# The shared expert's turning and down products move from the seventh octet to the fifth

## The chip, the core and the metric

The program runs on one core of one Trainium2 chip. The core has five engines that run side by side: TensorE (PE, with its weight loads PEld), VectorE (DVE), ScalarE (ACT), GpSimd (POOL) and SyncE (SP, which here issues nearly all DMAs). Sixteen DMA engines move the data. The metric is the device time of one execution in microseconds. The kernel before takes 1185.26 us, the median of three runs between 1184.73 and 1186.56 us.

## The reference

Two layers of a decoder trunk over 256 tokens of width 1024, all in float32. Each layer mixes tokens (sliding-window attention with sinks in layer 1, differential attention in layer 2, memory cross-attention in both), normalises, and then runs a mixture of experts: 64 routed experts of hidden width 256, the best 8 for each token, and one shared expert for all tokens.

```
h = jax.nn.silu(xb @ w_gate[e]) * (xb @ w_up[e])
return h @ w_down[e]
...
shared = (jax.nn.silu(xt @ ws_gate) * (xt @ ws_up)) @ ws_down
return (routed + shared).reshape(B, S, D)
```

The change touches the last of these only: where in the row of routed experts the product `(...) @ ws_down` of the shared expert is computed.

## The kernel before, in words

The 64 experts of a layer are worked off in 32 pairs, pair by pair, and four pairs are an octet, so that there are eight octets, numbered 0 to 7. For each octet the tokens of its eight experts are gathered into `xg` by products with one-hot matrices (`gather`, line 848). For each pair, one `unit`, PE computes gate (line 1301) and up (line 1328), adds the outputs of an earlier pair onto the sums (line 1372), turns its hidden activations (line 1337) and computes the down product of the pair before it (line 1364). The last unit of an octet has the gather of the next octet ahead of that down product. The sums of all experts lie in four PSUM banks (`sums`), which stay open through the whole layer.

The weights of a pair are three DMAs of 2048 KB: gate, up and down. The store holds two pairs. SP issues each DMA as soon as PE is through with what lay there: gate two pairs ahead when PE has finished `gate` (semaphore `gated`), up when it has finished `up` (`hidden`), and down when it has finished `down` (`down_done`). SP goes through these waits in program order: gate, up, down, gate, up, down. One pair, number 16, is an exception: the kept pair. Its six matrices are loaded before the loop into buffers that are free by then (`home`, `lnrow`, `xT`, `x`, `memT`), so its place in the store is free for the pair two further on. It is the first pair of octet 4, the fifth octet.

The shared expert's hidden activations are computed before the loop. Still to be done in the loop are the turning of them (`shared_turn`, PE transposes at line 1187 into a part of the gate bank, and an ACT copy into `hsT`), and eight products with `ws_down` (`shared_down`, line 1196). `unit(..., shared=j)` adds them to the four units of one octet: a turning to unit 0, a turning and two products to unit 1, four products to unit 2, two products to unit 3. They stand behind `turn_h` and ahead of the gather and of the down product.

PE's code for a layer is written as octet 0, a loop over octets 1 to 3, octet 4, a loop over octet 5 alone, octet 6 with the shared work, octet 7. ACT's is octet 0, a loop over 1 to 5, octet 6, octet 7. DVE and SP have no part in the shared work and don't change. Each layer is written out once with this structure.

Of the kernel before, what the change touches and what calls it, by code (L numbers as in the profile page):

```python
# [52 lines left out]
OCT_PAIRS = OCTET // 2  # L53
OCTETS = NE // OCTET
RES_PAIR = 16
RES_STEP = RES_PAIR // UNROLL
RES_OCTET = RES_PAIR // OCT_PAIRS
SHARED_OCTET = OCTETS - 2
FIRST_PIECES = 4
HEADS_EARLY, HEADS_LATE = slice(0, 10), slice(10, 12)  # L60
MASKED = -1.0e32
# [17 lines left out]
def build_trunk(nc, x_in, xT_in, memT_in, w_in_a, sinks, w_in_b, lambda_qk, subln_g, w_mem_kv, w_out, ln_g, ln_b,  # L79
# [60 lines left out]
    with ExitStack() as ctx:  # L140
# [5 lines left out]
        def sem(name):  # L146
            if name not in named:
                named[name] = ctx.enter_context(nc.semaphore(name))
            return named[name]
# [673 lines left out]
        def _(pe):  # L823
# [34 lines left out]
            for l in range(DEPTH):  # L858
# [370 lines left out]
                def s_(name):  # L1229
                    return sem(f"{name}_{l}")  # L1230
# [31 lines left out]
                def turn_back(U, e, b):  # L1262

                    pe.wait_ge(s_("hot_ready"), U + 1)
                    pe.wait_ge(s_("back_ready"), U + 1)
                    pe.wait_ge(s_("gcol_ready"), U + 1)
                    hots = hot_tile[b][:].rearrange("p t s -> p (t s)")
                    product(banks[1][:, 128:140], [(hots, gparts[:, :, bass.ds(e, 2), :].rearrange("p t e i -> p t (e i)"))])
                    pe.transpose(banks[1][:, 0:64].bitcast(BF16), hots, ident_bf[:]).then_inc(s_("hot_used"), 1)  # L1269
# [12 lines left out]
                def gate(U, O, j, rs, kept, place):  # L1282
                    b, first = j % 2, place == 0
                    pe.wait_ge(s_(f"gate_landed{2 * b}"), rs * 16 + 16)
                    if place == 1:
                        pe.wait_ge(sem("gate_apart"), (l + 1) * 16)
                    if place in (2, 3):
                        pe.wait_ge(sem(f"gate_first{b}"), (l + 1) * 16)
                    for e in range(2):
                        if kept:  # L1290
                            pe.wait_ge(sem(f"kept_0{e}"), (l + 1) * 16)
                    w = [gate_view(b, e) for e in range(2)]
                    if kept:
                        w = [resident_view(0, e) for e in range(2)]
                    for k in range(KT):
                        if j == 0 and k == 0 and first:
                            chunk_out(O, 3)
                        if j == 0:
                            chunk_out(O, k)
                        for e in range(2):  # L1300
                            last = pe.matmul(gate_bank[slots_of(e), 0:HID], xg[:, k, slots_of(2 * j + e)], w[e][:, k, :],  # L1301
                                             start=(k == 0), stop=(k == KT - 1))
                        if place < 2 and k == KT // 2 - 1:
                            last.then_inc(s_("half_gated"), 1)
                    last.then_inc(s_("gated"), 1)
# [98 lines left out]
                def scatter(U, b):  # L1404
                    pe.wait_ge(s_("y_parted"), 2 * U + 2)
                    for half in range(2):
                        scatter_half(half, b)

                def unit(r, o, j, place=OCT_PAIRS, last=False, kept=False, kept_before=False, shared=None):
                    O = r * OCTETS + o  # L1410
                    U = O * OCT_PAIRS + j
                    b = j % 2
                    rs = 2 * O + j // 2
                    if shared in (1, 2):
                        pe.wait_ge(sem(f"shared_hT_{l}"), r * TT + (shared + 1))
                    gate(U, O, j, rs, kept, place)
                    if place == 0:
                        pe.wait_ge(sem("const"), CONSTS + (GATE_STEPS + 1) * l + GATE_STEPS)
                        turn_back(r * PAIRS, 0, 0)
                    if last:  # L1420
                        scatter(U - 2, j - 2)
                        down(U - 1, 1 - b, 2 * O + (j - 1) // 2, O + 1, U + 1, False, False)
                        up(U, j, rs, kept, r, place, by_halves=True)
                        scatter(U - 1, j - 1)
                        turn_h(U)
                        down_last(r, U, b)
                        return
                    up(U, j, rs, kept, r, place)
                    if place > 1:
                        scatter(U - 2, (j - 2) % OCT_PAIRS)  # L1430
                    turn_back(U + 1, OCTET * o + 2 * j + 2, 1 - b)
                    if place == 1:
                        down(U - 1, 1 - b, 2 * O, O + 1, U + 2, False, False)
                    turn_h(U)
                    if shared in (0, 1):
                        shared_turn(shared, r)
                    for q in ((), (0,), (1, 2), (3,))[shared or 0]:
                        shared_down(q, r)
                    ahead = j == OCT_PAIRS - 1
                    if ahead:  # L1440
                        gather(O + 1, U + 2)
                    if place > 1:
                        down(U - 1, 1 - b, 2 * O + (j - 1) // 2, O + 1 + ahead, U + 2, kept_before, place == 2)

                pe.wait_ge(sem("xlo"), XLO * l + 1)
                with pe.Fori(0, rounds) as r:
                    gather(r * OCTETS, None, first_gather_bank)
                    for j in range(OCT_PAIRS):
                        unit(r, 0, j, place=j)
                    with pe.Fori(1, RES_OCTET) as o:  # L1450
                        for j in range(OCT_PAIRS):
                            unit(r, o, j)
                    for j in range(OCT_PAIRS):
                        unit(r, RES_OCTET, j, kept=(j == 0), kept_before=(j == 1))
                    with pe.Fori(RES_OCTET + 1, SHARED_OCTET) as o:
                        for j in range(OCT_PAIRS):
                            unit(r, o, j)
                    for j in range(OCT_PAIRS):
                        unit(r, SHARED_OCTET, j, shared=j)
                    for j in range(OCT_PAIRS):  # L1460
                        unit(r, OCTETS - 1, j, last=(j == OCT_PAIRS - 1))
                    pe.wait_ge(s_("y_parted"), r * (2 * PAIRS) + (2 * PAIRS - 1))
                    scatter_half(0, OCT_PAIRS - 1)
                    pe.wait_ge(s_("y_first"), r * (2 * PAIRS) + 2 * PAIRS)
                    scatter_end(0)
                    pe.wait_ge(s_("y_parted"), r * (2 * PAIRS) + 2 * PAIRS)
                    scatter_end(1).then_inc(s_("rounded"), 1)
# [23 lines left out]
        def _(act):  # L1491
# [22 lines left out]
            for l in range(DEPTH):  # L1514
# [168 lines left out]
                def unit(r, o, j, first=False, last=False, shared=None):  # L1683
                    O = r * OCTETS + o
                    U = O * OCT_PAIRS + j
                    silu(U)
                    if last:
                        y_out(U - 1, (j - 1) % OCT_PAIRS)
                        hT_out(U, j % 2)
                        y_end(r, U)  # L1690
                        return
                    back_out(U + 1, (j + 1) % OCT_PAIRS)
                    hT_out(U, j % 2)
                    if shared in (0, 1):
                        shared_out(shared, r)
                    if j == OCT_PAIRS - 1:
                        gathered(O + 1)
                    if not first:
                        y_out(U - 1, (j - 1) % OCT_PAIRS)
# [7 lines left out]
                with act.Fori(0, rounds) as r:  # L1707
                    gathered(r * OCTETS, first_gather_bank)
                    back_out(r * PAIRS, 0)
                    for j in range(OCT_PAIRS):  # L1710
                        unit(r, 0, j, first=(j == 0))
                    with act.Fori(1, SHARED_OCTET) as o:
                        for j in range(OCT_PAIRS):
                            unit(r, o, j)
                    for j in range(OCT_PAIRS):
                        unit(r, SHARED_OCTET, j, shared=j)
                    for j in range(OCT_PAIRS):
                        unit(r, OCTETS - 1, j, last=(j == OCT_PAIRS - 1))
                act.activation(lamv[:, 7:8], eps[:], ACT.Sqrt)
# [413 lines left out]
```

## Time and profile before

| | |
|---|---|
| median of 3 runs | 1185.26 us |
| span of the profiled execution | 1183.3 us |
| PE busy | 1149.2 us (97%) |
| DVE, ACT, POOL busy | 347.2, 300.0, 56.4 us |
| DMA | 449.12 MB, mean 380 GB/s |

The span runs from the first to the last instruction; the 1.96 us by which the median is longer lie around it, and no other time of the profiled execution is given. Busy shares are of the span. The page divides the span into 40 slices of 29.6 us each; the digits there are tenths. A row of the PE timeline says when a run of alike instructions starts, how long it takes, its line and shapes, and in brackets how long PE was idle before it and what ended this.

### The profile page before, as it was taken

What the parts mean: (1) busy time and instruction counts of PE and PEld (TensorE: products, weight loads), DVE (VectorE), ACT (ScalarE), POOL (GpSimd) and SP (SyncE); (2) the same over time, 40 slices, a digit from 0 to 9 for tenths busy, and PEclk for the clock granted to TensorE, in tenths of its full rate; (3) what the DMA queues carried; (4) which work ended last, traced back from release to release, by engine and by line L of the source; (5) the groups of instructions that cost most, each with busy time, mean ns of one, the idle gap of its engine ahead of it and who ended that gap; (6) DMA issues with size and microseconds to landing.
All of it is one profiled execution on the core that took longest, in us unless ns stands there. A gap on an engine that the chain in (4) does not pass through costs nothing.

```text
span 1183.3 us, 22174 instructions
## 1 busy us (share of the span) xinstructions
PE 1149.2 (97%) x8846; PEld 688.0 (58%) x8846; DVE 347.2 (29%) x912; ACT 300.0 (25%) x713; POOL 56.4 (5%) x100
## 2 busy tenths in 40 slices
PE   9999999999999999999999999999999899999995
PEld 6865755555555555554787647555555555555552
DVE  0445522222122212121523557221222222121224
ACT  1454222212122212121214533122221212221222
POOL 1431100000001000000011001000000010000000
PEclk9999999999999999999999999999999999999998
DMA  9945999999999999999990558999999999999995
GB/s 375 418 161 185 349 418 426 428 428 428 429 428 421 429 426 427 426 426 418 406 364 2 230 233 343 408 426 426 429 429 428 428 423 427 426 426 428 428 423 204
DMA packets 42732, 449.12 MB, mean 380 GB/s; under 512 B 4512, under 2 KB 4896, under 8 KB 14240
## 3 DMA queue, kind: packets, MB, share of 16 engines
q1 hardware_dynamic: 41648, 443.30, 89.8%
q10 hardware_dynamic: 1008, 4.73, 1.0%
q8 instruction: 57, 0.93, 0.3%
q14 instruction: 19, 0.16, 0.0%
HBM read 446.96 MB, written 1.05 MB: 379 GB/s over the span
## 4 chain that ended last, share of the span: by engine, by line
PE 85%; DMA 9%; DVE 3%; ACT 1%; issue 1%; DVEq 0%; SPq 0%; ACTq 0%
PE bank L1301 18%; PE bank L1328 17%; PE bank L1364 17%; PE bank L848 7%; PE bank L867 6%; PE bank L1372 5%; PE bank L906 4%; DMA store<-in_w_gate 4%; DMA store<-in_w_down 3%; DMA store<-in_w_in_b 2%; PE bank L1337 2%; PE bank L1196 1%; PE bank L1066 1%; PE bank L1077 1%; ACT work L1498 1%
## 5 line engine op out<-in xcount | busy, mean ns | idle before, releaser
L1301 PE MATMUL bank<-store,work 128*64 128x256 f32 x1984 | 227.8, 382 | 5.3 <-DMA store<-in_w_gate 5.3
L1328 PE MATMUL bank<-store,work 128*64 128x256 f32 x1952 | 225.3, 379 | 6.2 <-issue 6.2
L1364 PE MATMUL bank<-store,work 128*32 128x512 f32 x1888 | 218.4, 595 | 3.1 <-ACT work L1498 2.9
L1301 PEld LDWEIGHTS bank<-store,work 128*64 128x64 f32 x1984 | 137.0, 137 | 116.1 <-issue 41.1
L1328 PEld LDWEIGHTS bank<-store,work 128*64 128x64 f32 x1952 | 145.0, 137 | 75.7 <-issue 11.6
L2030 DVE SCALAR_TENSOR_TENSOR yhalf<-bank,gcol,yhalf 128x512 fp32r<-128x512 f32 x124 | 92.9, 751 | 219.1 <-ACT yhalf L1664 219.1
L2022 DVE TENSOR_TENSOR work<-work,bank 128x256 f32<-128x256 f32 x64 | 27.0, 422 | 346.9 <-PE bank L1328 346.9
L1664 ACT ACTIVATE yhalf<-bank,gcol 128x512 fp32r<-128x512 f32 x124 | 85.1, 688 | 172.1 <-PE bank L1364 172.1
L1364 PEld LDWEIGHTS bank<-store,work 128*32 128x32 f32 x1888 | 56.1, 109 | 122.4 <-issue 110.7
L1498 ACT ACTIVATE work<-bank 128x512 f32<-128x512 f32 (+4 forms) x177 | 78.0, 441 | 105.8 <-PE bank L848 47.3
L1498 ACT ACTIVATE back<-bank 128x128 fp32r<-128x128 bf16 x64 | 17.8, 278 | 282.0 <-PE bank L1269 282.0
L867 PE MATMUL bank<-xT,store 128*128 128x256 f32 x352 | 77.9, 380 | 0.7 <-DMA store<-in_w_in_b 0.7
L1372 PE MATMUL bank<-yhalf,back 64*128 64x512 f32 x504 | 75.7, 418 | 0.0
L1742 DVE COPY work<-bank 128x512 f32<-128x512 f32 (+3 forms) x77 | 51.5, 672 | 70.8 <-PE bank L848 41.2
L867 PEld LDWEIGHTS bank<-xT,store 128*128 128x128 f32 x352 | 66.2, 190 | 10.4 <-DMA store<-in_w_in_b 1.1
L1654 ACT ACTIVATE work<-bank 128x256 f32<-128x256 f32 x64 | 24.6, 385 | 184.3 <-PE bank L1301 184.3
L848 PE MATMUL bank<-hot,xhalf 128*128 128x256 f32 x512 | 69.4, 290 | 1.0 <-DVE xhalf L1895 0.9
L848 PEld LDWEIGHTS bank<-hot,xhalf 128*128 128x128 f32 x512 | 64.0, 189 | 4.6 <-issue 2.1
L1372 PEld LDWEIGHTS bank<-yhalf,back 64*128 64x128 f32 x504 | 42.4, 184 | 30.1 <-issue 23.8
L906 PE MATMUL bank<-store,work 128*128 128x512 f32 x128 | 57.8, 594 | 0.0
L906 PEld LDWEIGHTS bank<-store,work 128*128 128x128 f32 x128 | 23.2, 190 | 23.4 <-issue 23.1
L819 POOL TENSOR_TENSOR x<-xhalf 128x1024 f32<-128x1024 f32 x4 | 9.6, 2426 | 475.3 <-PE bank L1364 475.3
(185 smaller groups left out, 822.7 us busy)
## 6 DMA issues: line engine op xcount, KB each, us to landing
store<-in_w_down SPq DMA_DIRECT2D x56, 2048.0 KB, 17.7
store<-in_w_gate SPq DMA_DIRECT2D x56, 2048.0 KB, 17.7
store<-in_w_up SPq DMA_DIRECT2D x52, 2048.0 KB, 19.2
store<-in_w_up SPq DMA_DIRECT2D x18, 1024.0 KB, 10.5
store<-in_w_gate SPq DMA_DIRECT2D x12, 1024.0 KB, 8.5
store<-in_w_in_b SPq DMA_DIRECT2D x3, 3072.0 KB, 22.4
store<-in_w_out SPq DMA_DIRECT2D x4, 2048.0 KB, 14.2
store<-in_w_down SPq DMA_DIRECT2D x6, 1024.0 KB, 11.7
```

The lines of the kernel that those rows point to most:

```text
L848: last = pe.matmul(dst, a, b, start=(n == 0), stop=(n == len(pairs) - 1))
L867: mm = pe.matmul(bank_at(g)[:, c * 256:(c + 1) * 256], w[:, k, c0 + c * P:c0 + (c + 1) * P], moving[:, k, :], start=(k == 0), stop=(k == K ...
L906: last = pe.matmul(bank_at(g)[:], mixT[:, c, t * P:(t + 1) * P], item_view((l, f"out{half}"), 512)[:, c, :], start=start, stop=(done == KT))
L1301: last = pe.matmul(gate_bank[slots_of(e), 0:HID], xg[:, k, slots_of(2 * j + e)], w[e][:, k, :], start=(k == 0), stop=(k == KT - 1))
L1328: last = pe.matmul(up_bank[slots_of(e), 0:HID], xg[:, k, slots_of(2 * j + e)], w[e][:, k, :], start=(k == 0), stop=(k == KT - 1))
L1364: last = pe.matmul(yb[half][rows_of(t, e), :], hT[b][:, f, slots_of(e, t)], w[e][:, f, half * 512:half * 512 + 512], start=(f == 0), stop= ...
L1372: pe.matmul(sums[2 * t + half][:], back[b][rows_of(t), :], yhalf[rows_of(t), n, half * 512:half * 512 + 512], start=False, stop=False)
L1498: return act.activation(dst, src, ACT.Copy)
L1664: act.activation(yhalf[:, 0, half * 512:half * 512 + 512], yb[half][:], ACT.Copy, scale=gcol[:, j:j + 1])\
L1742: return dve.tensor_copy(dst, src)
L2022: dve.tensor_tensor(hidrow, sg, up_bank[:, 0:HID], ALU.mult).then_inc(s_("h_ready"), 1)
L2030: dve.scalar_tensor_tensor(out=yhalf[:, 1, part], in0=yb[half][:], scalar=gcol[:, j:j + 1], in1=yhalf[:, 0, part].bitcast(F32), op0=ALU.mu ...
```

## The change

The octet with the shared work is now octet 4, the one with the kept pair. The octets behind it, 5 and 6, are one loop on PE and on ACT. No instruction of the computation is added or dropped; the code on PE is one octet per layer shorter, that on ACT one octet per layer longer.

```diff
-RES_OCTET = RES_PAIR // OCT_PAIRS
-SHARED_OCTET = OCTETS - 2
+MID_OCTET = RES_PAIR // OCT_PAIRS
...
-                    with pe.Fori(1, RES_OCTET) as o:
+                    with pe.Fori(1, MID_OCTET) as o:
                         for j in range(OCT_PAIRS):
                             unit(r, o, j)
                     for j in range(OCT_PAIRS):
-                        unit(r, RES_OCTET, j, kept=(j == 0), kept_before=(j == 1))
-                    with pe.Fori(RES_OCTET + 1, SHARED_OCTET) as o:
+                        unit(r, MID_OCTET, j, kept=(j == 0), kept_before=(j == 1), shared=j)
+                    with pe.Fori(MID_OCTET + 1, OCTETS - 1) as o:
                         for j in range(OCT_PAIRS):
                             unit(r, o, j)
-                    for j in range(OCT_PAIRS):
-                        unit(r, SHARED_OCTET, j, shared=j)
                     for j in range(OCT_PAIRS):
                         unit(r, OCTETS - 1, j, last=(j == OCT_PAIRS - 1))
...
-                    with act.Fori(1, SHARED_OCTET) as o:
+                    with act.Fori(1, MID_OCTET) as o:
                         for j in range(OCT_PAIRS):
                             unit(r, o, j)
                     for j in range(OCT_PAIRS):
-                        unit(r, SHARED_OCTET, j, shared=j)
+                        unit(r, MID_OCTET, j, shared=j)
+                    with act.Fori(MID_OCTET + 1, OCTETS - 1) as o:
+                        for j in range(OCT_PAIRS):
+                            unit(r, o, j)
```

PE, layer 1, octet 4, from the end of the kept pair's unit 0 to the end of unit 1, before. `work` holds the activations, `acc` the shared down weights, `route` the turned shared activations, `x` and `memT` the kept pair's down weights.

```order
L1337 MATMUL bank<-ident,work 128x128 x2
L1344 ISA
L1356 ISA
L1364 MATMUL bank<-store,work 32x512 x16
L1301 MATMUL bank<-store,work 64x256 x16
L1328 MATMUL bank<-store,work 64x256 x16
L1405 ISA
L1372 MATMUL bank<-yhalf,back_55 128x512 x8
```

The same place in the changed kernel (its line numbers are one lower):

```order
L1336 MATMUL bank<-ident,work 128x128 x2
L1183 REGISTER_ALU
L1184 ISA
L1186 MATMUL bank<-ident,work 128x128 x2
L1343 ISA
L1355 ISA
L1363 MATMUL bank<-store,work 32x512 x16
L1414 REGISTER_ALU
L1300 MATMUL bank<-store,work 64x256 x16
L1327 MATMUL bank<-store,work 64x256 x16
L1404 ISA
L1371 MATMUL bank<-yhalf,back_55 128x512 x8
```

The turning stands ahead of the down product whose end releases a DMA of down weights; two units further on, eight products in all have come in ahead of such down products in the same way.

PE, layer 1, the end of unit 2 and unit 3 of the written octet 6, before:

```order
L1196 MATMUL bank<-acc,route 128x512 x4
L1364 MATMUL bank<-store,work 32x512 x16
L1301 MATMUL bank<-store,work 64x256 x16
L1328 MATMUL bank<-store,work 64x256 x16
L1405 ISA
L1372 MATMUL bank<-yhalf,back_53 128x512 x8
L848 MATMUL bank<-gparts,hot_tile_56 128x12
L1269 MATMUL bank<-ident_bf,hot_tile_56 128x128
L1337 MATMUL bank<-ident,work 128x128 x2
L1196 MATMUL bank<-acc,route 128x512 x2
```

In the changed kernel octet 6 is the second pass of the loop, and the body of that loop has in the same place:

```order
L1363 MATMUL bank<-store,work 32x512 x16
L1300 MATMUL bank<-store,work 64x256 x16
L1327 MATMUL bank<-store,work 64x256 x16
L1404 ISA
L1371 MATMUL bank<-yhalf,back_53 128x512 x8
L847 MATMUL bank<-gparts,hot_tile_56 128x12
L1268 MATMUL bank<-ident_bf,hot_tile_56 128x128
L1336 MATMUL bank<-ident,work 128x128 x2
```

The products with `acc` are gone from there; nothing else moved.

## Rows read from the trace of the kernel before

**Rows 1.** The page: busy time, and transfer rate in 40 slices.

```profile
PE 1149.2 (97%) x8846; PEld 688.0 (58%) x8846; DVE 347.2 (29%) x912; ACT 300.0 (25%) x713; POOL 56.4 (5%) x100
...
GB/s 375 418 161 185 349 418 426 428 428 428 429 428 421 429 426 427 426 426 418 406 364 2 230 233 343 408 426 426 429 429 428 428 423 427 426 426 428 428 423 204
```

**Rows 2.** Chain of waits, 520 to 600: start, length, what.

```profile
539.83 18.76 DMA store<-in_w_down
558.63 3.64 PE bank L1364 x32
...
572.07 24.57 DMA store<-in_w_in_b
```

**Rows 3.** PE timeline, octet 7 of both layers: start, length, line, [idle before].

```profile
543.96 3.67 PE L1328 MATMUL bank<-store,work 128*64 128x256 f32 x32 [0.65 <-issue]
...
553.69 3.67 PE L1301 MATMUL bank<-store,work 128*64 128x256 f32 x32 [0.88 <-DMA store<-in_w_gate]
...
1151.22 3.67 PE L1301 MATMUL bank<-store,work 128*64 128x256 f32 x32 [0.88 <-DMA store<-in_w_gate]
```

**Rows 4.** PE timeline, layer 1: first down product behind three gathers; last shared products.

```profile
397.84 3.64 PE L1364 MATMUL bank<-store,work 128*32 128x512 f32 x32 [0.21 <-ACT work L1498]
...
451.10 3.64 PE L1364 MATMUL bank<-store,work 128*32 128x512 f32 x32 [0.21 <-ACT work L1498]
...
505.58 1.88 PE L1196 MATMUL bank<-acc,route 128*128 128x512 f32 x4
...
511.58 3.64 PE L1364 MATMUL bank<-store,work 128*32 128x512 f32 x32 [0.20 <-ACT work L1498]
```

**Rows 5.** SP timeline, layer 1: DMA issues of octet 4, and one of octet 7.

```profile
385.20 0.33 SPq L464 DMA_DIRECT2D store<-in_w_down  x1
...
392.15 0.33 SPq L464 DMA_DIRECT2D store<-in_w_up  x1
401.66 0.33 SPq L464 DMA_DIRECT2D store<-in_w_down  x1
...
531.12 0.33 SPq L464 DMA_DIRECT2D store<-in_w_gate  x1
```

**Rows 6.** SP timeline, layer 2: the same places.

```profile
990.32 0.33 SPq L464 DMA_DIRECT2D store<-in_w_up  x1
999.83 0.33 SPq L464 DMA_DIRECT2D store<-in_w_down  x1
...
1129.28 0.33 SPq L464 DMA_DIRECT2D store<-in_w_gate  x1
```

**Rows 7.** DMA view of windows 392:393, 401:402, 529:533: size, us from issue to landing.

```profile
store<-in_w_up SPq DMA_DIRECT2D x1, 2048.0 KB, 18.0
...
store<-in_w_down SPq DMA_DIRECT2D x1, 2048.0 KB, 13.4
...
store<-in_w_gate SPq DMA_DIRECT2D x1, 2048.0 KB, 22.5
```

**Rows 8.** The same of windows 990:991, 999:1000.5, 1129:1130, in layer 2.

```profile
store<-in_w_up SPq DMA_DIRECT2D x1, 2048.0 KB, 16.6
...
store<-in_w_down SPq DMA_DIRECT2D x1, 2048.0 KB, 12.3
...
store<-in_w_gate SPq DMA_DIRECT2D x1, 2048.0 KB, 21.9
```

**Rows 9.** The same of window 703:704, where no other transfer is under way.

```profile
store<-in_w_gate SPq DMA_DIRECT2D x1, 2048.0 KB, 7.4
```

**Rows 10.** Stages: us, PE, PEld, DVE, ACT, POOL busy, PEclk, DMA share, GB/s.

```profile
235.30:353.00 117.70, 112.66 (x982) 64.33 (x976) 26.95 (x61) 25.25 (x50) 0.00 (x0) 1.00 1.01 429
```

**Rows 11.** DMA queues, code blocks: windows 225:353, 447:507, 507:554: packets, MB, share.

```profile
q14 instruction: 1, 0.01, 0.0%
...
q8 instruction: 4, 0.07, 0.4%
...
q8 instruction: 4, 0.07, 0.6%
```

## The prediction

> **What bounds the kernel now.** I read the page first: PE is busy 97% of the span, and yet the transfer rate is 420 to 430 GB/s in nearly every slice of the two expert stages [rows 1]. So both are near a limit, and the busy shares don't say which one sets the end. The chain of waits does, at the end of octet 7: it goes through a DMA of down weights that is issued at 539.83 and lands 18.76 us later, at 558.59, and PE's down product starts at 558.63, with the landing [rows 2]. PE's own timeline shows the same before that: idle 0.65 us ahead of an up product, and 0.88 us ahead of a gate product, released by its weights; in layer 2 again 0.88 us [rows 3]. The reader is to see in the issue and landing rows that this is a queue: the gate weights issued at 531.12 land 22.5 us later, at 553.6, which is the 553.69 at which PE starts on them [rows 3, 5, 7]. One transfer of 2048 KB takes 2.097 MB / 429 GB/s = 4.89 us at the rate of the full stretch [rows 10], so four or five are always in line. Hence PE waits for the stream of weights at the end of both layers; and at the start of layer 2 it waits for the same stream again, 24.57 us in the chain for `in_w_in_b` [rows 2]. What counts is how much this stream is ahead or late there.
>
> **What the change moves on PE.** In octet 6 of before, the first down product behind the gather comes 511.58 - 451.10 = 60.48 us after that of the octet before; a plain octet takes 451.10 - 397.84 = 53.26 us [rows 4]. The shared work thus costs 7.2 us of PE, turnings and waits for ACT's copy included. In layer 2 I take the same. After the change octet 4 is longer by 7.2 us and octet 6 shorter by 7.2 us. Everything in octet 7 is asked for at the same time as before, so as to PE alone the change costs 0. DVE and POOL have only this shift. ACT issues its two copies of `route` two octets earlier, and waits for PE all through these octets; I cost that at 0, and its cover is the idle time that ACT has in each unit (it is busy 25% of the span [rows 1]).
>
> **What it moves in the stream.** SP's DMAs of octet 4 are issued when PE lets go of a buffer, so they are late by what PE has done of the shared work by then. Nothing is issued past such a wait, since SP keeps its order: behind a waiting down transfer stand the next gate and up. The last down product of octet 4 stands behind all of the shared work and the gather, so its transfer, issued at 401.66 before [rows 5], is issued at 401.66 + 7.2 = 408.9. The transfer ahead of it, up weights issued at 392.15, lands 18.0 us later, at 410.2 [rows 5, 7]. It is late too in issue (by 7.2 less the last two products, 1.88 us on PE [rows 4], that is by some 5.4, so at 397.6), but not in landing, as it still stands in line: the landings are 4.89 apart, and the one before it lands at 405.3. The same holds for the down transfer of 385.20, which comes at 390.7 and, alone, would land at 398.1, where before it landed at 410.2 - 2 x 4.89 = 400.4. So the line stays full up to 410.2, and then the late down transfer has come only 1.3 us ahead of that. This isn't enough: a transfer that finds no other takes 7.4 us from issue to the landing of its last part [rows 9], 2.5 us more than 4.89. It lands at 408.9 + 7.4 = 416.3; before, at 401.66 + 13.4 = 415.1 [rows 5, 7]. **Layer 1: 1.2 us late.** In layer 2 the line is shorter at the same place: the up transfer lands at 990.32 + 16.6 = 1006.9, the down transfer before at 999.83 + 12.3 = 1012.1, and after at 999.83 + 7.2 + 7.4 = 1014.4 (on before's clock) [rows 6, 8]. **Layer 2: 2.3 us late.** For the following issues the line is full again: gate is issued 3.6 us behind that down transfer, which itself takes 4.89 us to move.
>
> The price of the empty line is bounded from both sides. From below: if a transfer that comes 1.3 us ahead still follows without a gap, layer 1 loses nothing, and in layer 2, where it comes at 1007.0 against 1006.9, only its start, 2.5 us at most, and at least 0.1. From above: the whole start, 2.5 us, in each layer, 5.0 us. I take 1.2 and 2.3, since the row of the idle line is the nearest there is.
>
> The Trainium skill gives that start as a fixed 2.0 us beside bytes at 436 GB/s ("DMA: Bandwidth & Descriptors", section "Anatomy of one DMA — SWDGE (gpsimd) path", a fit for DMAs issued from GpSimd). The trace has 7.4 us where this rule gives 6.8; by the rule the sum would be 1.2 us lower, near 1186.6. The row decides [rows 9].
>
> **What it gives back.** From the landing at 415.1 to the one at 553.6 in octet 7 are 138.5 us for 28 transfers, whose rate alone would need 28 x 4.89 = 136.9: 1.6 us too many. In layer 2 it is 1151.2 - 1012.1 = 139.1, so 2.2 too many [rows 5 to 8]. What else moves there are blocks of code of 16 KB: four in octet 6 and four in octet 7 [rows 11], none in 128 us of a loop, where only one small block of the other queue stands [rows 11], and there the rate is 429 [rows 10]. A block delays one of the sixteen DMA engines, and a transfer has landed only when the slowest engine is through. In the changed kernel octet 6 runs code that is there already, so four blocks a layer go. But one block that hits an engine which is level with the others costs nearly all of its delay, some 1.4 us by my estimate (1.6 and 2.2 us are what the slowest engine took from eleven or twelve of them, and it can't have been hit by many). So I leave 1.4 in both layers and give back 0.2 in layer 1 and 0.8 in layer 2. The bounds: 0 given back, or all of it, 3.8 us.
>
> **Sum.** Layer 1: + 1.2 - 0.2 = + 1.0. Layer 2: + 2.3 - 0.8 = + 1.5. Both stand on the path, as PE already waits at the end of each layer, and at the start of layer 2 for the same stream. Against the profiled span: 1183.3 + 2.5 = 1185.8 us; with the 1.96 us between the span and the median of the runs, 1187.8 us, 0.21% slower. What a measurement of this kernel can tell from no change is about 0.2%, 2.4 us.
>
> **Rivals.**
> (a) *The line doesn't run dry in effect*, or what it loses is given back by the missing blocks. For it speaks that in layer 1 the late transfer comes before the last part of the one ahead has landed; against it layer 2, where it comes after it. The sum is then between - 0.5 and + 1.5: 1185.5 us.
> (b) *The stream gains*: the blocks of octet 6 cost more than the dry spot. It needs the start hidden, that is under 1 us of the 2.5, and the 1.6 and 2.2 us of excess mostly gone. PE can then use what it waits now in octet 7, 0.65 + 0.88 in layer 1 and 0.88 in layer 2 [rows 3]: 2.4 us less, 1182.9 us. This ends on the faster side. It begins to decide when the late transfer's start costs less than 1.0 us on average in a layer.
> (c) *The dry spot costs its full start* and the engines hit by code are the late ones: + 2.5 a layer and nothing given back: 1190.3 us. For it speaks layer 2, where the issue is no earlier than the last landing.
> (d) *The loop over octets 5 and 6 costs a jump back.* By the rows a loop of this length runs at full rate without code transfers [rows 10, 11]. Should PE have to load its code again, each layer would pay at least one start of 2.5 and one block of 1 us (four blocks are 0.4% of 16 engines over 60 us): 2 x 3.5 us beside the sum, 1194.8 us. The Trainium skill says that a taken branch to a target outside the fetched window forces a load before execution goes on ("Runtime: NRT & Kernel Launch", section "Instruction fetch mechanics"); this loop's body is as long as that of octets 1 to 3, which shows no such load.
>
> **How the numbers follow.** Forecast (+ 1.6 to + 4.0): 0.46. (a) 0.33. (b) 0.07. (c) 0.12. (d) 0.02. The forecast's own range, 1186.9 to 1189.3, is cut by the 0.2% bound at 1187.6: some three fifths of it lie above. Slower: 0.6 x 0.46 + 0.12 + 0.02 + a little of (a) = 0.45. Faster: (b) and a twentieth part of (a), 0.07. Same: 0.48. The predicted time is the likeliest's, 1187.8; the range 1184.6 to 1190.0 takes in (a) and most of (c).
>
> **What would show it.** In the changed profile: the down transfer behind octet 4's gather issued some 7.2 us later than 401.66, landing 7.4 us after its issue, and the one in layer 2 likewise; a dip of the rate near 410 and near 1009; PE's idle time in octet 7 longer by 1.0 and 1.5 us in sum, released by weights; no blocks of code in octet 6. The prediction is wrong if that down transfer lands at its old time, if PE's waits in octet 7 don't grow, or if octet 4 isn't longer by as much as octet 6 is shorter.

## The result, and the profile after

The changed kernel takes 1190.08 us, the median of five runs between 1189.76 and 1190.52. The kernel before, run beside it, takes 1185.73 us (five runs, 1184.73 to 1186.56). The ratio is 1.0036 with a 95% interval of 1.0025 to 1.0047: it is slower by 4.35 us, or 0.37%. The forecast was 2.5 us slower; its sign held, its size was too small. It was worked out from a before of 1185.26 us, and the ratio puts the changed kernel at 1189.5 us on that scale, 0.5 us inside the range; the median 1190.08 itself lies 0.08 us above it. Three far slower executions (2362.18 us of kernel 1 and 2361.13 us of kernel 6 below, 4300.88 us of the kernel before) enter no ratio, and without them the medians of kernels 1 and 6 are 1192.04 and 1185.98 us.

The page of the changed kernel: the span; busy time; the rate in 40 slices of 29.7 us; the queue of PE's code (packets, MB, share).

```profile
span 1188.2 us, 22210 instructions
...
PE 1149.6 (97%) x8846; PEld 688.3 (58%) x8846; DVE 347.1 (29%) x912; ACT 300.1 (25%) x713; POOL 56.4 (5%) x100
...
GB/s 371 417 162 190 350 412 425 428 429 427 429 427 415 377 426 430 427 429 419 420 370 1 229 232 351 402 422 429 427 429 428 429 418 402 405 427 429 427 426 221
...
q8 instruction: 49, 0.80, 0.3%
```

No engine has more to do than before, to within 0.4 us [rows 1]; the span is 4.9 us longer. What differs is the rate in slice 14, 377 GB/s where 429 stood, and in slices 34 and 35, 402 and 405 where 427 and 426 stood [rows 1]. These are the ends of octet 4 of the two layers. The windows show it more sharply (us, busy PE, PEld, DVE, ACT, POOL, granted clock, DMA share, GB/s):

```profile
386.00:405.00 19.00, 19.00 (x145) 11.13 (x144) 3.90 (x9) 4.22 (x8) 0.00 (x0) 1.00 1.00 417
405.00:412.00 7.00, 6.78 (x62) 3.15 (x63) 2.87 (x5) 1.98 (x3) 0.00 (x0) 1.00 0.66 239
...
409.00:409.70 0.70, 0.70 (x10) 0.20 (x4) 0.37 (x1) 0.09 (x1) 0.00 (x0) 1.00 0.06 23
...
412.00:420.00 8.00, 8.00 (x76) 4.47 (x76) 1.29 (x4) 1.05 (x3) 0.00 (x0) 1.00 0.99 420
420.00:459.00 39.00, 38.95 (x344) 22.68 (x334) 8.99 (x22) 9.55 (x19) 0.00 (x0) 1.00 1.01 428
...
1008.00:1012.00 4.00, 4.00 (x40) 1.86 (x34) 1.70 (x3) 1.38 (x2) 0.00 (x0) 1.00 0.51 135
```

From 405 to 412 the DMA engines are busy for 0.66 of the time: 0.34 x 7 = 2.4 us of transfer are missing. From 1008 to 1012 it is 0.49 x 4 = 2.0 us. In the same windows of before the share is 0.99 and 1.00. PE works on nearly all the while. It is the stream of weights that stood still, and only for these moments.

The issues of SP around that place, in both layers:

```profile
398.62 0.33 SPq L463 DMA_DIRECT2D store<-in_w_up  x1
409.73 0.33 SPq L463 DMA_DIRECT2D store<-in_w_down  x1
413.35 0.33 SPq L463 DMA_DIRECT2D store<-in_w_gate  x1
...
1010.06 0.33 SPq L463 DMA_DIRECT2D store<-in_w_down  x1
1013.70 0.34 SPq L463 DMA_DIRECT2D store<-in_w_gate  x1
```

The DMA view of windows 398:399, 409:411 and 531.5:532.5, then 1010:1010.5 and 1132:1133 (size, us from issue to landing):

```profile
store<-in_w_up SPq DMA_DIRECT2D x1, 2048.0 KB, 12.2
...
store<-in_w_down SPq DMA_DIRECT2D x1, 2048.0 KB, 8.5
...
store<-in_w_gate SPq DMA_DIRECT2D x1, 2048.0 KB, 23.9
...
store<-in_w_down SPq DMA_DIRECT2D x1, 2048.0 KB, 7.6
...
store<-in_w_gate SPq DMA_DIRECT2D x1, 2048.0 KB, 23.7
```

The up weights land at 398.62 + 12.2 = 410.8. The down transfer is issued at 409.73, 1.1 us before that, and lands at 418.2. A plain transfer would have landed 4.89 us behind the one before it, at 415.7. In octet 7, PE meets what this left behind:

```profile
541.22 3.67 PE L1300 MATMUL bank<-store,work 128*64 128x256 f32 x32 [0.65 <-DMA store<-in_w_gate]
...
546.15 3.67 PE L1327 MATMUL bank<-store,work 128*64 128x256 f32 x32 [1.26 <-issue]
...
555.88 3.67 PE L1300 MATMUL bank<-store,work 128*64 128x256 f32 x32 [0.86 <-DMA store<-in_w_gate]
...
1156.07 3.67 PE L1300 MATMUL bank<-store,work 128*64 128x256 f32 x32 [0.90 <-DMA store<-in_w_gate]
```

In layer 1 these are three waits where there were two, 2.77 us in all where they were 1.53 [rows 3]. In layer 2 there are three as well, 0.48 + 1.26 + 0.90 = 2.64 us, where before had one of 0.88 us in its octet 7. And the chain of waits at the seam of the layers (start, length, what):

```profile
540.69 20.05 DMA store<-in_w_down
560.78 3.64 PE bank L1363 x32
...
574.23 25.12 DMA store<-in_w_in_b
599.39 0.70 PE bank L866 x2
```

It is the chain of before with the same links [rows 2], later by 2.15 us at the down product, and its link of `in_w_in_b` is 0.55 us longer.

### The profile page after: what moved, and what is told of

It reads as the page before. It is cut to its first block, busy times and chain, and to the rows that moved or that the text cites. A ratio compares the mean times of both kernels' runs of the same rounds, so it can differ in the third digit from the quotient of the medians.

```text
span 1188.2 us, 22210 instructions
## 1 busy us (share of the span) xinstructions
PE 1149.6 (97%) x8846; PEld 688.3 (58%) x8846; DVE 347.1 (29%) x912; ACT 300.1 (25%) x713; POOL 56.4 (5%) x100
## 3 DMA queue, kind: packets, MB, share of 16 engines
q10 hardware_dynamic: 1008, 4.73, 1.0%
## 4 chain that ended last, share of the span: by engine, by line
PE 84%; DMA 10%; DVE 3%; ACT 1%; issue 1%; DVEq 0%; SPq 0%; ACTq 0%
PE bank L1300 18%; PE bank L1327 17%; PE bank L1363 17%; PE bank L847 7%; PE bank L866 6%; PE bank L1371 5%; PE bank L905 4%; DMA store<-in_w_gate 4%; DMA store<-in_w_down 3%; DMA store<-in_w_in_b 2%; PE bank L1336 2%; PE bank L1195 1%; PE bank L1065 1%; PE bank L1076 1%; ACT work L1495 1%
```

## Experiments

All stand beside runs of the kernel before. "Landing" is issue plus the DMA view's time from issue to landing. The clocks of two traces are shifted against each other by what came earlier, so times of different traces are compared from issue to landing, or with that shift taken off. The trace of the changed kernel is already 0.84 us behind before's ahead of octet 4 of layer 1, where nothing differs, and 2.99 us behind ahead of octet 4 of layer 2. For a kernel below, the shift is read at the issue of 348.39 us in layer 1 and of 946.58 us in layer 2 (times of before). In the expectations, L is the theory of the line that runs dry behind octet 4's gather.

**1. The loop or the place?** The changed kernel with octet 6 written out behind the loop, as in the kernel before; the work stays in octet 4.

```diff
-                    with pe.Fori(MID_OCTET + 1, OCTETS - 1) as o:
+                    with pe.Fori(MID_OCTET + 1, OCTETS - 2) as o:
                         for j in range(OCT_PAIRS):
                             unit(r, o, j)
+                    for j in range(OCT_PAIRS):
+                        unit(r, OCTETS - 2, j)
```

> The changed kernel with PE's octet 6 written out again behind a loop over octet 5 alone, as before the change; the shared work stays in octet 4. Theory L (the late down transfer behind octet 4's gather finds the line of transfers empty): that transfer is still issued about 8 us later than before and restarts the line; four blocks of code a layer come back, so nothing is faster than the changed kernel: 1190 to 1193 us. Rival C (it is the new loop over octets 5 and 6, or the other code layout, that costs): back to the time before, 1185 to 1187 us.

Measured: 1192.13 us, ratio 1.0051 (1.0038 to 1.0064), some 2 us above the changed kernel. The code is back, in octet 6 (window 460:506) and in the whole program:

```profile
q8 instruction: 3, 0.05, 0.4%
...
q8 instruction: 57, 0.93, 0.3%
```

The expectation of 1190 to 1193 us held. So the loop over octets 5 and 6 is not what costs; written code costs more. The eight blocks that went (57 to 49) were worth some 2 us, so without their going the place of the work would have cost about 6. The intervals of the two ratios overlap, so the 2 us are a median and not a sharp figure.

**2. The same work one octet later.** The kernel before, with the shared work in octet 5 and a loop over octet 6 alone.

```diff
-SHARED_OCTET = OCTETS - 2
+SHARED_OCTET = OCTETS - 3
...
-                    with pe.Fori(RES_OCTET + 1, SHARED_OCTET) as o:
+                    for j in range(OCT_PAIRS):
+                        unit(r, SHARED_OCTET, j, shared=j)
+                    with pe.Fori(SHARED_OCTET + 1, OCTETS - 1) as o:
...
```

> The kernel before with the shared work in octet 5 (written out) and octet 6 as a loop of one pass; as much code as before. Theory L: behind octet 5's gather the line before was 14 us long (issue at 454.93, the transfer ahead of it lands at 468.9), so 7.2 us of delay leave 6.8 us and it never runs dry: 1185 to 1187 us, no difference from before. Rival E (work that is earlier in the layer delays all issues from there on, wherever it stands): about half of the 4.4 us of the change or more, 1187.5 to 1190 us.

Measured: 1185.87 us, ratio 1.0001 (0.9992 to 1.0009). The expected 1185 to 1187 us held. The down transfer behind the gather of octet 5 is issued 7.2 us later than in before (462.09 against 454.93), as late as the one of octet 4 in the changed kernel. Its issue and landing (window 462:463):

```profile
462.09 0.33 SPq L464 DMA_DIRECT2D store<-in_w_down  x1
...
store<-in_w_down SPq DMA_DIRECT2D x1, 2048.0 KB, 11.3
```

At 11.3 us to the landing it found others in line, and it lands at 473.4, no later than before's (454.93 + 18.9 = 473.8). The same 7.2 us of PE work and the same delay cost nothing here, so it is the place of the work that matters: before has 13.4 us from issue to landing behind octet 4's gather [rows 7] and 18.9 us behind octet 5's. That the line is short there because the kept pair's weights aren't in the stream fits the order of the issues, but no run moved that pair, so this part is argued and not shown.

**3. The down product ahead of the shared products.** The changed kernel, so that the down transfer needn't wait for them.

```diff
-                    for q in ((), (0,), (1, 2), (3,))[shared or 0]:
-                        shared_down(q, r)
...
+                    for q in ((), (0,), (1, 2), (3,))[shared or 0]:
+                        shared_down(q, r)
```

> The changed kernel with the shared products (not the turnings) behind the down product of their unit instead of ahead of it and of the gather. PE does the same work in the octet, but the late transfer is issued about 1.8 us sooner (7.2 - 1.8 = 5.4 us late). Theory L: the dry spot shrinks by up to 1.8 us a layer, of which the missing double hits of code blocks take some back: 1186.5 to 1188.5 us. Rival C (code layout): no change, 1190 us. Rival P (PE is simply longer in the way in octet 4): no change, 1190 us.

Measured: 1189.81 us, ratio 1.0035 (1.0022 to 1.0048). The expected 1186.5 to 1188.5 us was missed: nothing was won over the changed kernel that can be measured. The issues, and the landings of windows 407:408 and 413:414:

```profile
407.62 0.33 SPq L463 DMA_DIRECT2D store<-in_w_down  x1
413.16 0.33 SPq L463 DMA_DIRECT2D store<-in_w_gate  x1
...
store<-in_w_down SPq DMA_DIRECT2D x1, 2048.0 KB, 8.3
...
store<-in_w_gate SPq DMA_DIRECT2D x1, 2048.0 KB, 9.7
```

The down transfer is issued 6.0 us later than before's (with the shift of 0.08 us; 5.4 were expected) and lands at 415.9, only 0.9 us later. But the gate transfer behind it now has the last shared products ahead of it: it is issued 5.54 us behind the down transfer where the changed kernel has 3.62, and lands at 422.9, 6.9 us behind it instead of 4.89, so it slips by 2.05 more. The delay was handed on to the next transfer of a line that had nothing in it. The time is the same whichever of the two is late.

**4. The work at the end of the stream.** The changed kernel's loops, with the shared work in units 0 to 2 of octet 7.

```diff
-                    for q in ((), (0,), (1, 2), (3,))[shared or 0]:
+                    for q in ((), (0,), (1, 2, 3))[shared or 0]:
...
-                        unit(r, OCTETS - 1, j, last=(j == OCT_PAIRS - 1))
+                        unit(r, OCTETS - 1, j, last=(j == OCT_PAIRS - 1), shared=j if j < OCT_PAIRS - 1 else None)
...
```

> The loops of the changed kernel on PE (1 to 3, octet 4 written, 5 and 6, octet 7), but the shared work in the first three units of octet 7. Theory L: no dry spot in octet 4, four blocks of code a layer fewer than before, and PE, which is 7.2 us ahead of before when octet 7 begins, waits there for weights, so that the shared work fills waits: 1183 to 1185.7 us. Rival Q (PE is the bound in the last octet, and work there is paid in full or in part): 1186 to 1195 us.

Measured: 1189.62 us, ratio 1.0039 (1.0026 to 1.0052). The theory's own expectation was missed here, and its rival's, that work in the last octet is paid in full or in part, held. From 493 to 547 us, that is in octets 6 and 7, the stream was 1.5 to 1.8 us ahead of before's, with as few code blocks as in the changed kernel (49), yet PE waited for it all the same, ahead of the shared work, and then did that work in full:

```profile
492.83 3.67 PE L1300 MATMUL bank<-store,work 128*64 128x256 f32 x32 [0.91 <-DMA store<-in_w_gate]
...
497.77 3.67 PE L1327 MATMUL bank<-store,work 128*64 128x256 f32 x32 [1.26 <-issue]
...
546.96 5.32 PE L1195 MATMUL bank<-acc,route 128*128 128x512 f32 x12
555.91 1.93 SPq L481 DMA_DIRECT2D store<-in_w_down  x4
```

The last down weights are issued 3.0 us later than before's (552.87). Work that PE does ahead of the waits of the last two octets fills time that PE would spend waiting; the same work behind the waits comes on top. So the shared work is bounded on two sides: it must come after the line has refilled, and before PE runs into the stream.

**5. No shared work in the row.** The changed kernel's loops without the turnings and down products.

```diff
-                        unit(r, MID_OCTET, j, kept=(j == 0), kept_before=(j == 1), shared=j)
+                        unit(r, MID_OCTET, j, kept=(j == 0), kept_before=(j == 1))
...
-                        unit(r, MID_OCTET, j, shared=j)
+                        unit(r, MID_OCTET, j)
```

> The loops of the changed kernel, with the shared expert's turnings and down products left out altogether (its part of the output is missing). PE has 7.2 us less to do in a layer, 14.4 us in all. Theory L (the stream of weights sets the end): only the dry spots and PE's tail go, and the time stays within some 3 us of before, 1182 to 1185 us. Rival P (PE is the bound): 14.4 us under the changed kernel, 1175.7 us.

Measured: 1664.58 us, and this time says nothing, so that neither the expected 1182 to 1185 us nor the rival's 1175.7 can be judged by it: without the shared part layer 2 gets other values, and its queue q1 moves 639 MB where before's moves 443, about the routed weights of one layer more, so that layer seems to need a second round. Layer 1 of its trace can be read. Without 7.2 us of PE's work, the end of layer 1 isn't earlier: the gate weights that before issues at 531.12 land 0.3 us earlier, PE waits in octets 6 and 7, and the first load of the next layer is issued 1.15 us later. PE is bound by the stream there, so the 7.2 us are free, or nearly so, where they stand in before. The waits grew so long that something else appeared (PE timeline; then two windows with their granted clock):

```profile
542.26 3.67 PE L1327 MATMUL bank<-store,work 128*64 128x256 f32 x32 [1.25 <-issue]
...
553.36 5.36 PE L1300 MATMUL bank<-store,work 128*64 128x256 f32 x32 [2.26 <-DMA store<-in_w_gate]
...
552.00:558.00 6.00, 4.64 (x28) 2.78 (x30) 0.64 (x1) 0.00 (x0) 0.00 (x0) 0.72 0.97 401
558.00:565.00 7.00, 7.00 (x64) 2.95 (x62) 1.50 (x2) 1.76 (x3) 0.00 (x0) 1.00 1.02 376
```

After 2.26 us without work the granted clock was 0.72 in the window, between the two levels of 1.2 and 2.4 GHz, and 32 products took 5.36 instead of 3.67 us. The wait cost 1.7 us more than itself. Without these 1.7 us the layer would have ended about 0.5 us sooner than before's, so at most that much of the 7.2 us shows.

**6 and 7. How much delay does octet 4 bear?** Half and a quarter of the products in octet 4, the others in octet 7. `qs` says which products a unit has.

```diff
-                        unit(r, MID_OCTET, j, kept=(j == 0), kept_before=(j == 1), shared=j)
+                        unit(r, MID_OCTET, j, kept=(j == 0), kept_before=(j == 1), shared=j, qs=((), (0, 1), (), ())[j])
...
-                        unit(r, OCTETS - 1, j, last=(j == OCT_PAIRS - 1))
+                        unit(r, OCTETS - 1, j, last=(j == OCT_PAIRS - 1), qs=((2,), (3,), (), ())[j])
```

> The loops of the changed kernel; in octet 4 the turnings and the first half of the shared products (both in unit 1), in octet 7 the second half (units 0 and 1). The down transfer behind octet 4's gather is then about 4.1 us late instead of 7.2 and 8, with the line 4.4 us long in layer 1 and 3.0 us in layer 2 when it is issued, over the 2.5 us that a start takes. Theory L: no dry spot, four blocks of code a layer fewer than before, PE 3.6 us ahead when octet 7 begins, of which it waits a part: 1183 to 1186 us, before or a little better. Rival Q (work in octet 7 is paid in full, since PE has waited ahead of it): 1187 us or more. If half of the dry-spot loss stays in spite of the length of the line: 1187 to 1188 us.

> As the split, but only the first two of the eight shared products in octet 4 (unit 1), and six in octet 7 (four in unit 0, two in unit 1). The late transfer is 2.3 us late. Theory L with PE's own limit in octet 7 (there 7.2 us of work cost 2 to 3 us a layer): no dry spot, but 5.4 us of PE's work behind waits of about 2 us in octet 6: 1184.5 to 1187.5 us, not better than the half split. If octet 7 had room for all of it: 1183 us.

The second has `((), (0,), (), ())` in octet 4 and `((1, 2), (3,), (), ())` in octet 7. Measured: 1186.09 us, ratio 1.0009 (1.0000 to 1.0018), and 1184.99 us, ratio 0.9999 (0.9990 to 1.0007). The first lies 0.09 us above its expected 1183 to 1186 us; the second lies within 1184.5 to 1187.5, though 1.1 us under the first, where "not better" was expected; the intervals of the two ratios overlap. Their down transfers, of the first and of the second kernel (windows 405:407 and 403:405):

```profile
405.79 0.33 SPq L463 DMA_DIRECT2D store<-in_w_down  x1
...
store<-in_w_down SPq DMA_DIRECT2D x1, 2048.0 KB, 10.1
```

```profile
404.05 0.33 SPq L463 DMA_DIRECT2D store<-in_w_down  x1
...
store<-in_w_down SPq DMA_DIRECT2D x1, 2048.0 KB, 10.9
```

The traces are 0.22 and 0.18 us behind before's ahead of octet 4; this is taken off in what follows. With all the work in octet 4, some 7.2 us later, this transfer lands 2.3 us later than in before. With half of it, 3.9 us later, it lands 0.6 us later; with a quarter, 2.2 us later, at its old time. In layer 2 it lands 1.3 us later with half of the work and 0.5 us with a quarter (9.7 and 10.6 us from issue to landing). The DMA engines are busy throughout in both kernels: their share is 1.00 and 1.01 from 405 to 412, where the changed kernel has 0.66, and 1.00 from 1008 to 1012, where it has 0.51. So a delay is nearly free as long as the transfer still stands in line. Neither kernel beats the one before by more than can be measured. That the code blocks that went and the work moved behind octet 7's waits about cancel here is a reading and was not tested apart.

**8. The changed kernel again**, for a second trace.

> The changed kernel once more, unchanged, to part what its trace shows from the scatter of single traces. Its trace was 0.8 us behind that of before already ahead of octet 4, where nothing is changed. If that is scatter: here within 0.3 us of before at the DMA issue of 348.4 us, and the time again 3.5 to 5 us over before, with a late transfer behind octet 4's gather that lands 2 to 3 us late in both layers. If it belongs to the change: 0.8 us behind again.

Measured: 1190.12 us, ratio 1.0039 (1.0025 to 1.0052). The late down transfer takes 8.7 us to land in layer 1, and 8.7 in layer 2:

```profile
store<-in_w_down SPq DMA_DIRECT2D x1, 2048.0 KB, 8.7
```

Ahead of octet 4 this trace is only 0.13 us behind before's, where the first was 0.84, so that part belongs to the scatter of single executions. With the shifts of this trace taken off (0.13 and 2.77 us), the late transfer lands 2.5 us later than before's in layer 1, as expected, and 3.6 us later in layer 2, more than the expected 2 to 3.

## Why the prediction was right, and where it missed

**What bounds the kernel.** It held. PE waits for the weights at octet 7 and at the seam, and kernel 5 shows that PE's own 7.2 us there are covered by the stream, all but at most 0.5 us.

**What moves on PE.** It held to 0.02 us. The changed trace has the first down product behind three gathers of layer 1 here:

```profile
345.40 3.64 PE L1363 MATMUL bank<-store,work 128*32 128x512 f32 x32 [0.21 <-ACT work L1495]
...
405.90 3.64 PE L1363 MATMUL bank<-store,work 128*32 128x512 f32 x32 [0.22 <-ACT work L1495]
...
459.17 3.64 PE L1363 MATMUL bank<-store,work 128*32 128x512 f32 x32 [0.21 <-ACT work L1495]
...
512.45 3.64 PE L1363 MATMUL bank<-store,work 128*32 128x512 f32 x32 [0.21 <-ACT work L1495]
```

The octet with the shared work is 60.50 us long (60.48 before), the next two are 53.27 and 53.28 [rows 4].

**The issue of the late transfer.** It held: 409.73 - 0.84 = 408.9, as forecast, and in layer 2 1010.06 - 2.99 = 1007.07, forecast 1007.0. The up transfer ahead of it lands at 410.84 - 0.84 = 410.0, forecast 410.2.

**The landing of the late transfer, mis-sized in layer 1.** The prediction took 7.4 us from issue to landing, from a line that is idle and without code [rows 9]. It took 8.5 and 8.7 us in the two traces, so the landing was 2.3 and 2.5 us late and not 1.2. In layer 2 it took 7.6 us (8.7 in the second trace): 2.5 us late where 2.3 was forecast, and 3.6 in the second trace. Kernel 1, issued at the same point of its octet, needed 9.4 and 9.2 us. A start of 7.4 us is thus the least of what was measured, and the prediction used it as the typical one.

The prediction also took the line for full until the transfer ahead had landed. A transfer has landed when the slowest of its sixteen DMA engines is through, and the trace has one such time for each engine. Of the up weights ahead, fifteen engines are through by 409.57 us and the last at 410.84. So when the down transfer was issued at 409.73, one engine alone had work left; from 409.0 to 409.7 the engines' share was already 0.06 (window above). To come 1.1 us ahead of the last landing was no lead at all. In layer 2 it was the same: at the issue at 1010.06 fourteen engines were through, and the last one at 1011.12. Of the down transfer of layer 1, fifteen engines are through by 417.27, 7.5 us after its issue, about as on the idle line, and the last at 418.22.

What makes that last engine late isn't settled. A block of PE's code on it is the obvious reading. The queues of window 410:418 of the first trace (packets, MB, share) have one, and 0.8% of sixteen engines over 8 us are 1.0 us of one engine:

```profile
q8 instruction: 1, 0.02, 0.8%
```

But the transfer of layer 2 has a block too (window 1010:1018) and took 7.6 us. In the second trace, layer 2, the queues of window 1009.5:1018.5 are this one row, without a block, and it took 8.7 us:

```profile
q1 hardware_dynamic: 205, 3.03, 87.5%
```

In kernel 3 no block starts between issue and landing in either layer (windows 407.5:416 and 1009:1018), and it took 8.3 and 7.6 us. A block between issue and landing is thus neither needed for a long landing nor enough for one. The cause of what comes on top of 7.4 us stays open.

**What is given back.** From that landing to the one of the gate weights of octet 7 (531.98 + 23.9 = 555.88 by PE's start) the changed trace has 137.6 us for 28 transfers, before 138.5 [rows 5, 7]: 0.9 us given back, forecast 0.2. In layer 2 it is 138.3 against 139.1 [rows 6, 8], 0.8 as forecast. In the second trace it is 137.4 and 138.6 us, so 1.1 and 0.5 us given back. The prediction spread before's excess over eleven or twelve blocks; in its own stretch, 415.1 to 553.6, there are nine, and nine in layer 2. No code block is left in octet 6:

```profile
459.00:513.00 54.00, 53.62 (x472) 30.07 (x476) 13.35 (x30) 12.20 (x25) 0.00 (x0) 1.00 1.01 429
```

```profile
q1 hardware_dynamic: 1590, 23.17, 100.8%
```

The last line is the only row among the queues of window 459:513, where the code queue had four blocks before [rows 11]. So octet 6 now runs at the full 429 GB/s. Kernel 1, which brings the blocks back and loses some 2 us, agrees with the 1.7 us of both layers, within what the two ratios allow.

**The sum up to octet 7.** PE's gate product there starts at 555.88; with 0.84 taken off and 553.69 before [rows 3], layer 1 is late by 1.35 us (forecast 1.0). In layer 2 it is 1156.07 - 1151.22 - 2.99 = 1.86 us (forecast 1.5). Two errors of layer 1, 1.1 too little for the landing and 0.7 too little for what is given back, nearly cancelled.

**From layer to layer, the step that failed.** The prediction carried each layer's loss to the end as it stood, and put what happens between the layers at nothing. Of the 2.99 us by which octet 4 of layer 2 is late, 0.84 were there ahead of everything and 1.35 came from layer 1; the other 0.8 came between: 0.55 us in the wait for `in_w_in_b`, 0.28 up to octet 3 of layer 2. The second trace has 1.4 us between the layers, 0.9 of them in that wait. The wait's length doesn't go with the late transfer: it is 24.57 us in before and 24.53 in kernel 3, which has the late transfer, and 25.64 in kernel 6, which is as fast as before. What sets it stays open.

Together: 1.35 + 0.83 + 1.86 = 4.0 us from this trace, against 4.35 us between the medians, whose ratio is good to some 1.3 us either way. So the forecast's +2.5 lacks 0.7 us in its own two terms and 0.8 in what it carried over. The second trace has 1.27 + 1.37 + 3.08 = 5.7 us: the same layer 1, and twice the forecast in layer 2. There the late transfer lands 3.6 us late, and the gate transfer behind it 6.6 us after it instead of 4.89: fifteen engines are through by 1022.1, the last at 1025.1, and a block of code starts at 1023.0. So layer 1's loss is firm, and those of layer 2 and of the seam differ by 1.2 and 0.5 us between two executions of the same kernel. The forecast's sign follows from its mechanism, which held; that layer 1 came within 0.4 us is in part luck, as two errors cancelled. The 1.96 us that the prediction added between span and median are 1.7 in the profiled execution of the changed kernel (1189.9 against 1188.2 us).

**The rivals.** (a), no dry line in effect, fell: the stream stood still for 2.4 and 2.0 us. (b) fell with it, though kernels 1 and 4 show the gain it spoke of, 1.5 to 2 us. (c), the full start of 2.5 in each layer with nothing given back, is nearest in time, 1190.3 us, and half right in mechanism: 2.3 and 2.5 us were lost, which is about that start, but 1.7 were given back. That its sum is nearest is luck: it leaves out both these 1.7 and the 0.8 us that came between the layers. (d), the price of the jump back, fell by kernel 1 and by the row above: the body is run twice with no block of code. The Trainium skill's rule on a taken branch outside the fetched window ("Runtime: NRT & Kernel Launch", section "Instruction fetch mechanics") was not at work in this loop; the trace doesn't show such a load.

## What to carry to other kernels

Where transfers are issued as the compute engine frees buffers, work put ahead of a release delays its transfer, and this is free only as long as other transfers stand in line: here, in layer 1, 2.2 us of delay were free and 7.2 cost 2.3. The line is empty for most DMA engines before the last landing is reported, here by more than 1 us, so a transfer must come earlier than that landing suggests. Read the line's depth from the time between issue and landing (13.4 us where one transfer takes 4.89 and an idle line 7.4), put extra work where that time is long and ahead of the place where the engine begins to wait, and look for the line's shortest place behind a gap in the stream, such as a pair kept elsewhere (here argued from the order of the issues). Moving the late work behind one release only hands the delay to the next one (kernel 3).

## What the runs showed of the hardware

A loop body of a whole octet runs a second time with no code block, and eight blocks of 16 KB fewer were worth some 2 us of 1190 by the medians, though all 49 that are left are 0.3% of the DMA engines' time. The share of a small queue thus doesn't say what it costs; my reading, as in the prediction, is that it holds up one engine, and the transfer lands with the slowest. In the late transfer of layer 1 fifteen engines were through within 0.7 us (416.6 to 417.3), and the sixteenth 0.95 us after them. And a wait of 2.26 us of PE was followed by a granted clock of 0.72, so that 32 products took 1.7 us longer; waits of 1.26 us left them at 3.67 us.
